# Prompt cross attention with token-major scores: a maximum subtracted, probabilities turned on TensorE

## The chip, the cores and the metric

The kernel runs on all 8 cores of one Trainium2 chip, the same program on each, with one prompt sequence and 16 sample sequences per core. Each core has TensorE (PE, its weight loads PEld), VectorE (DVE), ScalarE (ACT), GpSimd (POOL) and SyncE (SP, here only a DMA queue). The engines run independent instruction streams, each in its written order, and meet at semaphores. The metric is the device time in microseconds (us) of the slowest core, as the median of several runs.

## What is computed

One decoder layer: a retention branch, a convolution branch and a cross-attention branch, merged by sigmoid gates, then a feed-forward part. The change is in the cross attention of the prompt (q: 2048 tokens, 4 heads of 256; memory: 256 tokens):

```python
def _cross_attention(q, mem_k, mem_v):
    s = jnp.einsum('blhd,bnhd->bhln', q.astype(jnp.float32), mem_k.astype(jnp.float32)) * (XA_HEAD_DIM ** -0.5)
    p = jax.nn.softmax(s, axis=-1)
    o = jnp.einsum('bhln,bnhd->blhd', p, mem_v.astype(jnp.float32))
    return o.astype(q.dtype)
```

## The kernel before

A core takes its 2048 prompt tokens in two tiles (`u` = 0, 1) of 1024 tokens, `NC` = 8 chunks of 128. In each tile the stages follow one another: gated convolution, retention (q, k, v, g, s0 blocks), then the query stage treated here, then s2 (gate of the cross attention and its output), s1/co, out, and the feed-forward groups. The samples' work is woven into tile 0: `samples_at(it)` issues, at fixed step numbers, the update of a retention state (`s_state`: 8 small matmuls, then 4 of 256 columns; one state every third step of the query stage), later the samples' attention. A state's 512 KB come in by SP's queue into one of four buffers, ACT casts them, PE and DVE use and update them, SP stores them and then loads the next into a buffer that has become free. In tile 1 the query stage has no such work.

All waiting is written out. PE's stream is a list of groups; a PSUM bank is taken in a ring (`bank`), and its next user waits for the engine that read it. In tile 0 the ring has 6 banks in this stage, since one holds the samples' sums; in tile 1 it has 8. Rows of 512 words in SBUF (`ta`, four of them) are taken in turn as well (`row`).

The query stage before: 16 query groups (`qx`; line 463 of the profile, 8 matmuls of 512 columns each) give the transposed queries `qxT`, for j = 0, 1 (two heads each), m = 0 to 3 (column block) and hf = 0, 1 (token half). DVE copies each group to bf16 (L1864). The scores are made transposed, memory tokens on the partitions: `scores(h, i)` (L939) multiplies keys `kTm` by 512 tokens of `qxT`, two matmuls per bank, 16 banks per tile. Eight of these stand one behind each query group of j = 1, and eight stand together at the end. ACT exponentiates each bank (L1375, 128x512, no maximum subtracted) straight into `eT`, which is the stationary operand of the output products (L974, 257 columns: the last column of `vaug` is one and gives the sum). DVE divides by that sum and multiplies by the gate (L1877, L1884). The s2 stage alternates a gate group (`token_group`, L463; its sigmoid on ACT at L1384) with the two output products of a chunk. In tile 0 a group of 32 small matmuls for the samples' queries (`s_columns`) stands behind each half.

Weights come in blocks of 1024x512 by POOL's queue into four buffers; the next load waits for the last group that used its buffer.

## Time and profile before

| | us |
|---|---|
| median of 3 runs (1640.74 to 1647.97) | 1645.51 |
| the profiled execution, its own time | 1648.06 |
| its span on the slowest core (core 0) | 1646.5 |
| spans of the 8 cores | 1630.8 to 1646.5 |
| PE busy on core 0 | 1471.7 (89%) |
| DVE busy | 805.3 (49%) |
| ACT busy | 593.4 (36%) |
| POOL busy | 558.9 (34%) |

The profile is of one execution, on its slowest core. Busy time is time in which an instruction runs. Matmuls are pipelined, so that one that is shown with 380 ns may be followed by the next 216 ns after its start; the pace is read from the starts. PEclk is the granted clock of TensorE as a share of 2.4 GHz, so 0.50 is 1.2 GHz. "idle before" is how long an engine did nothing before an instruction, with the instruction that released it. The query stage lies at 384 us to 428 us in tile 0 and at about 1212 us to 1248 us in tile 1; s2 follows it up to 467 us and 1284 us.

### The profile page before, as it was taken

How to read it: one execution, taken by the hardware profiler on the slowest of the kernel's cores; microseconds unless marked ns; L12 is line 12 of the kernel's file. 1: busy time of each engine (PE TensorE's matmuls, PEld its weight loads, DVE VectorE, ACT ScalarE, POOL GpSimd, SP SyncE). 2: the span in 40 equal slices, each digit the busy share in tenths (PEclk: the TensorE clock that was granted, in tenths of full speed). 3: DMA queues.
4: the chain of work that ended last, by engine and by line, in shares of the span. 5: the costliest groups of instructions: out<-in, count | busy, mean ns of one | idle time of the engine just before them, and what ended most of it. 6: DMA issues, size and time to landing. Idle time of an engine off the chain costs nothing.

```text
span 1646.5 us, 28836 instructions; the slowest of 8 cores (1630.8 to 1646.5 us)
## 1 busy us (share of the span) xinstructions
PE 1471.7 (89%) x9526; PEld 756.8 (46%) x9526; DVE 805.3 (49%) x1466; ACT 593.4 (36%) x990; POOL 558.9 (34%) x590
## 2 busy tenths in 40 slices
PE   2897879998996778999989898979899998999998
PEld 1455335454553343444444465444445544444443
DVE  2455385654552353444445455766464335434345
ACT  4221156473431144333344311475744214312112
POOL 2664236552342210011023575447543431000001
PEclk9899989998998979999999999989999998999999
DMA  9574843746696859998996774244537246555332
GB/s 226 104 148 75 134 90 53 127 79 135 137 229 132 192 150 194 163 169 158 172 199 164 167 132 84 61 91 77 91 60 127 39 69 130 97 77 77 53 51 109
DMA packets 168631, 198.60 MB, mean 121 GB/s; under 512 B 7662, under 2 KB 152302, under 8 KB 168314
## 3 DMA queue, kind: packets, MB, share of 16 engines
q0 software_dynamic: 92544, 106.31, 44.1%
q1 hardware_dynamic: 75946, 90.45, 18.3%
q8 instruction: 84, 1.38, 0.4%
q14 instruction: 57, 0.47, 0.1%
HBM read 265.68 MB, written 39.31 MB: 185 GB/s over the span
## 4 chain that ended last, share of the span: by engine, by line
PE 66%; DMA 14%; issue 6%; ACT 5%; DVE 5%; POOL 3%; SPq 1%; DVEq 0%; ACTq 0%; POOLq 0%
PE ps L463 55%; DMA S32s<-sret 6%; DMA wbuf<-w_in 4%; PE ps L740 3%; DMA zc<-scr_z 2%; DMA xin<-xp 2%; DVE td L1710 1%; ACT zT L1258 1%; PE ps L561 1%; ACT zp L1264 1%; PE ps L939 1%; ACT v_bf L1272 1%; PE ps L974 1%; PE ps L874 1%; POOL ta L2145 1%
## 5 line engine op out<-in xcount | busy, mean ns | idle before, releaser
L463 PE MATMUL ps<-actT,wbuf 128*128 128x512 bf16 x2304 | 531.4, 389 | 18.3 <-DMA wbuf<-w_in 11.4
L463 PE MATMUL ps<-wbuf,actT 128*128 128x512 bf16 x1536 | 358.7, 384 | 5.0 <-DVE actT L1922 2.2
L463 PEld LDWEIGHTS ps<-actT,wbuf 128*128 128x128 bf16 x2304 | 226.2, 100 | 297.0 <-issue 51.8
L463 PE MATMUL ps<-wbuf,rT 128*128 128x512 bf16 x1024 | 229.9, 382 | 0.2
L463 PEld LDWEIGHTS ps<-wbuf,actT 128*128 128x128 bf16 x1536 | 148.9, 99 | 174.6 <-issue 18.1
L1954 DVE SCALAR_TENSOR_TENSOR rT<-ps,ta 128x512 bf16<-128x512 f32 x128 | 88.5, 691 | 165.4 <-ACT ta L1428 165.4
L463 PEld LDWEIGHTS ps<-wbuf,rT 128*128 128x128 bf16 x1024 | 98.4, 98 | 117.6 <-issue 6.4
L1428 ACT ACTIVATE ta<-ps 128x512 f32<-128x512 f32 x128 | 76.4, 597 | 210.1 <-PE ps L463 209.3
L2081 POOL TENSOR_TENSOR Ab<-wtab,chant 128x1152 bf16<-128x1152 bf16 x64 | 133.8, 2124 | 51.4 <-PE ps L740 39.9
L1974 DVE TENSOR_TENSOR merged<-ps,merged 128x512 f32<-128x512 f32 x128 | 88.1, 690 | 113.3 <-PE ps L463 111.7
L1710 DVE TENSOR_TENSOR td<-ps,cs 128x512 f32<-128x512 f32 x128 | 79.7, 682 | 22.6 <-PE ps L463 17.2
L2025 POOL DMA_DIRECT2D wbuf<-w_dn x16 | 14.1, 884 | 186.4 <-PE ps L463 150.9
L2025 POOL DMA_DIRECT2D wbuf<-w_in x40 | 36.6, 917 | 119.4 <-PE ps L549 49.6
L740 PE MATMUL ps<-up,Ab 128*128 128x256 bf16 x576 | 68.7, 279 | 1.1 <-DVE gns L1636 0.6
L1903 DVE TENSOR_TENSOR td<-ps,ta 128x512 f32<-128x512 f32 x32 | 22.1, 691 | 96.8 <-PE ps L463 59.2
L2031 POOL TENSOR_SCALAR sml<-sml 128x1 f32<-128x1 f32 x50 | 12.2, 243 | 168.7 <-ACT xs L1086 129.8
L2145 POOL TENSOR_TENSOR ta<-ta,rowg 128x512 f32<-128x512 f32 x32 | 40.7, 1272 | 77.8 <-ACT ta L1319 37.4
L2186 POOL TENSOR_TENSOR mbf<-merged,td 128x512 bf16<-128x512 f32 x32 | 40.5, 1268 | 76.7 <-DVE td L1903 76.6
L1587 DVE TENSOR_TENSOR uc<-ps,ta 128x512 bf16<-128x512 f32 x32 | 34.4, 1075 | 59.7 <-ACT ta L1175 59.5
L474 PE MATMUL ps<-ident_b,xs 128*128 128x128 bf16 x272 | 26.4, 255 | 39.7 <-DVE xs L1462 39.7
L740 PEld LDWEIGHTS ps<-up,Ab 128*128 128x128 bf16 x576 | 56.5, 100 | 11.1 <-issue 1.6
L463 PE MATMUL ps<-wbuf,zT 128*128 128x512 bf16 x256 | 60.8, 381 | 0.0
(235 smaller groups left out, 1894.8 us busy)
## 6 DMA issues: line engine op xcount, KB each, us to landing
wbuf<-w_in POOLq DMA_DIRECT2D x40, 1024.0 KB, 15.1
S32s<-sret SPq DMA_DIRECT2D x32, 512.0 KB, 7.6
srs<-S32s SPq DMA_DIRECT2D x32, 512.0 KB, 6.6
wbuf<-w_up POOLq DMA_DIRECT2D x16, 1024.0 KB, 12.0
wbuf<-w_dn POOLq DMA_DIRECT2D x16, 1024.0 KB, 9.3
xin<-xp SPq DMA_DIRECT2D x24, 512.0 KB, 7.7
Kb<-ck POOLq DMA_DIRECT2D x16, 512.0 KB, 9.9
Vb<-cv POOLq DMA_DIRECT2D x16, 512.0 KB, 11.6
```

The source lines that it names most:

```text
L463: ins = pe.matmul(out, lhsT(kc), rhs(kc), start=kc == 0, stop=kc == 7)
L474: ins = pe.transpose(PSB[b][:, C(dc)], x[:, C(dc)], ident_b)
L740: ins = pe.matmul(PS[b][:, gi * NP:(gi + 1) * NP], a[:, 2 * gp + gi, m, :], us_[:, 2 * gp + gi, m:m + NP], start=m == 0, stop=m == MT - 1)
L1428: act.activation(t, PS[BANK[key]], AF.Square).then_inc(a_out.s, a_out.hit(*key))
L1587: dve.tensor_tensor(uc[cc % 2][:, :, hf * 128:(hf + 1) * 128], PS[BANK[key]].rearrange("p (n r) -> p r n", r=PH), t.rearrange("p (n r) -> ...
L1710: dve.tensor_tensor(r, p, t, ALU.mult).then_inc(d_out.s, d_out.hit(*k, i))
L1954: dve.scalar_tensor_tensor(rT[j // 2 % 2][:, j % 2 * 4 + m, H(hf)], PS[BANK[key]], 0.0, tar(key), ALU.is_gt, ALU.mult).then_inc(d_out.s, d ...
L1974: dve.tensor_tensor(x, PS[BANK[key]], x, ALU.add).then_inc(d_out.s, d_out.hit(*key))
L2025: pool.dma_start(out=wbuf[s], in_=wsrc(b), max_dma_last_dim=2048).then_inc(wcast[s].s, wcast[s].hit(b))
L2081: ins = pool.tensor_tensor(Ab[cc % 2][:, gi].rearrange("p m (c k) -> p (m c) k", k=32), wtab[:, g, :].unsqueeze(2).broadcast_to([128, MT * ...
L2145: pool.tensor_tensor(tar(key), tar(key), rowbt[:, H(j)], ALU.mult).then_inc(p_out.s, p_out.hit(*key))
L2186: pool.tensor_tensor(mbf[:, c, H(j)], merged[:, c, H(j)], tdr(key), ALU.add).then_inc(p_out.s, p_out.hit(*key))
```

## The change

The scores are made token by token: a unit k = 8 j + c is one chunk of 128 tokens with the two heads of j. Its scores are 4 matmuls of 256 columns into one bank, queries stationary and keys moving (L941 of the changed kernel). DVE takes the maximum of each head's 256 columns and multiplies it by -1/16 (`peak`: a tensor_reduce of 128x512 to 2 columns and a tensor_scalar of 2 columns). ACT exponentiates with this as bias, in two instructions of 256 columns, into a bf16 view of a `ta` row (L1390). PE turns the row back with 4 transposes of 128x128 (L952), and ACT copies the 512 turned columns to `eT` (L1398). The output products are as before, and need no row maximum, as their last column is made from the same probabilities.

The query groups run hf outside and m inside, so that units can start after the fourth: behind group `slot` stand the transposes of unit `slot - 6` and the scores of unit `slot - 4`. The units 12 to 15 follow the last group, and the transposes of units 14 and 15 stand behind the first two gate groups of s2. ACT and DVE have the matching orders. Three waits of POOL and SP that named the last score bank now name the scores of unit 15.

```diff
+    ta_b = [t.bitcast(BF16)[:, 0:512] for t in ta]
...
-    eT = [tile("eT%d" % h, [2, NT], BF16, at=r_at + 16384 + 4096 * h) for h in range(4)]
+    eT = tile("eT", [NH, 2, NT], BF16, at=r_at + 16384)
...
-            def scores(h, i):
-                n, hf = i // 2, i % 2
-                key = P + ("sx", h, n, hf)
+            def scores(k):
+                j, c = divmod(k, NC)
+                key = P + ("sx", k)
+                b, s, v = bank(key, a_out, *P, "px", k)
+                if v:
+                    pe.wait_ge(s, v)
+                pe.wait_ge(d_out.s, d_out.at(*P, "qx", j, 3, c // 4))
+                for hh in range(2):
+                    for e in range(2):
+                        ins = pe.matmul(PS[b][:, hh * NMEM:(hh + 1) * NMEM], qxT[j][:, 2 * hh + e, C(c)],
+                                        kTm[:, 2 * (2 * j + hh) + e, :], start=e == 0, stop=e == 1)
+                ins.then_inc(mm.s, mm.hit(*key))
+
+            def probs_T(k):
+                key = P + ("pT", k)
                 b, s, v = bank(key, a_out, *key)
                 if v:
                     pe.wait_ge(s, v)
-                pe.wait_ge(d_out.s, d_out.at(*P, "qx", h // 2, 2 * (h % 2) + 1, hf))
-                for e in range(2):
-                    ins = pe.matmul(PS[b], kTm[:, 2 * h + e, C(n)], qxT[h // 2][:, 2 * (h % 2) + e, H(hf)], start=e == 0,
-                                    stop=e == 1)
+                pe.wait_ge(a_out.s, a_out.at(*P, "px", k))
+                for i in range(4):
+                    ins = pe.transpose(PSB[b][:, C(i)], ta_b[row_of.get(("ta", P + ("px", k)), 0)][:, C(i)], ident_b)
                 ins.then_inc(mm.s, mm.hit(*key))
 
             for j in range(2):
                 blk = P + ("qx", j)
                 w = wblock(blk)
-                for m in range(4):
-                    for hf in range(2):
+                for hf in range(2):
+                    for m in range(4):
+                        slot = 8 * j + 4 * hf + m
                         key = P + ("qx", j, m, hf)
                         b, s, v = bank(key, d_out, *key)
                         if v:
                             pe.wait_ge(s, v)
                         group8(PS[b], lambda kc: w[:, kc, C(m)], lambda kc: actT[:, kc, H(hf)]).then_inc(mm.s, mm.hit(*key))
                         last_of[blk] = key
-                        if j == 1:
-                            scores(m // 2, 2 * (m % 2) + hf)
+                        if slot >= 6:
+                            probs_T(slot - 6)
+                        if slot >= 4:
+                            scores(slot - 4)
                         if u == 0:
-                            samples_at(8 * j + 2 * m + hf - N_QX)
+                            samples_at(slot - N_QX)
                 if u == 0:
                     s_columns(blk, ("s", "qx", j), (a_out, "s", "qx", j), actS)
-            for h in (2, 3):
-                for i in range(4):
-                    scores(h, i)
+            for k in range(12, 16):
+                probs_T(k - 2)
+                scores(k)
             for j in range(2):
                 for c in range(NC):
                     token_group("s2", j, c, (a_out, *P, "s2", j, c))
+                    if j == 0 and c < 2:
+                        probs_T(14 + c)
...
-                        pe.wait_ge(a_out.s, a_out.at(*P, "sx", h, 1, c // 4))
+                        pe.wait_ge(a_out.s, a_out.at(*P, "pT", NC * j + c))
                         for n in range(2):
-                            ins = pe.matmul(PS[b][:, 0:HD + 1], eT[h][:, n, C(c)], vaug[:, n, h, :], start=n == 0, stop=n == 1)
+                            ins = pe.matmul(PS[b][:, 0:HD + 1], eT[:, h, n, C(c)], vaug[:, n, h, :], start=n == 0, stop=n == 1)
...
-            if u == 0:
-                for n in range(N_QX // 2):
-                    samples_at(n - N_QX)
-            for h, i in [(h, i) for h in range(NH) for i in range(4)]:
-                if u == 0 and i == 0 and h % 2 == 0:
-                    s_queries(h // 2)
-                if u == 0 and h < 2:
-                    samples_at(4 * h + i - N_QX // 2)
-                key = P + ("sx", h, i // 2, i % 2)
+            def probs(k):
+                key = P + ("px", k)
+                t, s, v = row("ta", key, mm, *P, "pT", k)
+                p = ta_b[row_of["ta", key]]
+                act.wait_ge(s, v)
+                act.wait_ge(d_norm.s, d_norm.at(*P, "nm", k))
+                for hh in range(2):
+                    q = 48 + 2 * (k % 2) + hh
+                    ins = act.activation(p[:, hh * NMEM:(hh + 1) * NMEM], PS[BANK[P + ("sx", k)]][:, hh * NMEM:(hh + 1) * NMEM],
+                                         AF.Exp, scale=1.0 / 16.0, bias=sml[:, q:q + 1])
+                ins.then_inc(a_out.s, a_out.hit(*key))
+
+            def probs_turned(k):
+                j, c = divmod(k, NC)
+                key = P + ("pT", k)
                 act.wait_ge(mm.s, mm.at(*key))
-                act.activation(eT[h][:, i // 2, H(i % 2)], PS[BANK[key]], AF.Exp, scale=1.0 / 16.0).then_inc(
+                act.activation(eT[:, 2 * j:2 * j + 2, :, C(c)],
+                               PSB[BANK[key]][:, 0:512].rearrange("p (h n t) -> p h n t", h=2, n=2), AF.Copy).then_inc(
                     a_out.s, a_out.hit(*key))
+
+            for slot in range(16):
+                if slot >= 6:
+                    probs_turned(slot - 6)
+                if slot >= 4:
+                    probs(slot - 4)
+                if u == 0:
+                    samples_at(slot - N_QX)
+                    if slot % 8 == 7:
+                        s_queries(slot // 8)
+            for k in range(12, 16):
+                probs_turned(k - 2)
+                probs(k)
...
+                    if j == 0 and c < 2:
+                        probs_turned(14 + c)
...
+            def peak(k):
+                dve.wait_ge(mm.s, mm.at(*P, "sx", k))
+                mx = sml[:, 44 + 2 * (k % 2):46 + 2 * (k % 2)]
+                dve.tensor_reduce(mx, PS[BANK[P + ("sx", k)]].rearrange("p (h n) -> p h n", h=2), mybir.AxisListType.X,
+                                  ALU.max).then_inc(d_norm.s, d_norm.hit(*P, "mx", k))
+                dve.wait_ge(d_norm.s, d_norm.at(*P, "mx", k))
+                if k >= 2:
+                    dve.wait_ge(a_out.s, a_out.at(*P, "px", k - 2))
+                dve.tensor_scalar(sml[:, 48 + 2 * (k % 2):50 + 2 * (k % 2)], mx, -1.0 / 16.0, None, ALU.mult).then_inc(
+                    d_norm.s, d_norm.hit(*P, "nm", k))
+
             for j in range(2):
-                for m in range(4):
-                    for hf in range(2):
+                for hf in range(2):
+                    for m in range(4):
+                        slot = 8 * j + 4 * hf + m
                         key = P + ("qx", j, m, hf)
                         dve.wait_ge(mm.s, mm.at(*key))
                         dve.tensor_copy(qxT[j][:, m, H(hf)], PS[BANK[key]]).then_inc(d_out.s, d_out.hit(*key))
+                        if slot >= 4:
+                            peak(slot - 4)
                         if u == 0:
-                            samples_at(8 * j + 2 * m + hf - N_QX)
+                            samples_at(slot - N_QX)
+            for k in range(12, 16):
+                peak(k)
...
-                pool.wait_ge(mm.s, mm.at("p", 0, "sx", 3, 1, 1))
+                pool.wait_ge(mm.s, mm.at("p", 0, "sx", 15))
...
-                sp.wait_ge(mm.s, mm.at(*P, "sx", 3, 1, 1))
+                sp.wait_ge(mm.s, mm.at(*P, "sx", 15))
```

PE in tile 0, end of the query stage, before: `L463 ... actS` is the samples' query group, `L939` the scores, `wbuf0` the first gate group of s2.

```order
L463 MATMUL ps4<-actT_107,wbuf3_106 128x512 x8
L939 MATMUL ps5<-qxT0_138,kTm_162 128x512 x2
L463 MATMUL ps0<-actS_69,wbuf3_106 128x64 x32
L939 MATMUL ps1<-qxT1_139,kTm_162 128x512 x2
L939 MATMUL ps2<-qxT1_139,kTm_162 128x512 x2
L939 MATMUL ps3<-qxT1_139,kTm_162 128x512 x2
L939 MATMUL ps4<-qxT1_139,kTm_162 128x512 x2
L939 MATMUL ps5<-qxT1_139,kTm_162 128x512 x2
L939 MATMUL ps0<-qxT1_139,kTm_162 128x512 x2
L939 MATMUL ps1<-qxT1_139,kTm_162 128x512 x2
L939 MATMUL ps2<-qxT1_139,kTm_162 128x512 x2
L463 MATMUL ps3<-wbuf0_103,actT_107 128x512 x8
```

PE there now (`L952` transposes, `L941` scores, `L464` the groups):

```order
L464 MATMUL ps2<-actS_69,wbuf3_106 128x64 x32
L952 MATMUL ps3<-ident_b_44,ta2_85 128x128 x4
L941 MATMUL ps4<-kTm_159,qxT1_139 128x256 x4
L952 MATMUL ps5<-ident_b_44,ta3_86 128x128 x4
L941 MATMUL ps0<-kTm_159,qxT1_139 128x256 x4
L952 MATMUL ps1<-ident_b_44,ta0_83 128x128 x4
L941 MATMUL ps2<-kTm_159,qxT1_139 128x256 x4
L952 MATMUL ps3<-ident_b_44,ta1_84 128x128 x4
L941 MATMUL ps4<-kTm_159,qxT1_139 128x256 x4
L464 MATMUL ps5<-wbuf0_103,actT_107 128x512 x8
L952 MATMUL ps0<-ident_b_44,ta2_85 128x128 x4
L991 MATMUL ps1<-vaug_160,eT_140 128x257 x2
```

Behind the samples' group there are now four pairs of transposes and scores, where eight scores stood; the next transposes stand behind the first gate group.

ACT at the same place before (`L1375` exponentials, `L1362` the samples' queries):

```order
L1375 ACTIVATE eT1_141<-ps5 128x512
L1362 ACTIVATE qxTs_65<-ps0 128x256
L1375 ACTIVATE eT2_142<-ps1 128x512
L1375 ACTIVATE eT2_142<-ps2 128x512
L1375 ACTIVATE eT2_142<-ps3 128x512
L1375 ACTIVATE eT2_142<-ps4 128x512
L1375 ACTIVATE eT3_143<-ps5 128x512
L1375 ACTIVATE eT3_143<-ps0 128x512
L1375 ACTIVATE eT3_143<-ps1 128x512
L1375 ACTIVATE eT3_143<-ps2 128x512
```

ACT there now (`L1390` exponentials, `L1398` copies of turned probabilities, `L1421` the first sigmoid of s2):

```order
L1379 ACTIVATE qxTs_65<-ps2 128x256
L1398 ACTIVATE eT_140<-ps3 128x4x128
L1390 ACTIVATE ta0_83<-ps4,sml_70 128x256 x2
L1398 ACTIVATE eT_140<-ps5 128x4x128
L1390 ACTIVATE ta1_84<-ps0,sml_70 128x256 x2
L1398 ACTIVATE eT_140<-ps1 128x4x128
L1390 ACTIVATE ta2_85<-ps2,sml_70 128x256 x2
L1398 ACTIVATE eT_140<-ps3 128x4x128
L1390 ACTIVATE ta3_86<-ps4,sml_70 128x256 x2
L1421 ACTIVATE ta0_83<-ps5 128x512
L1398 ACTIVATE eT_140<-ps0 128x4x128
```

Where exponentials of whole banks followed one another, a copy of unit k - 2 now stands ahead of the two exponentials of unit k.

PE in the middle of the query stage of tile 0, before, one round of three groups (`L549` and `L561` are a sample's state):

```order
L463 MATMUL ps2<-actT_107,wbuf3_106 128x512 x8
L939 MATMUL ps3<-qxT0_138,kTm_162 128x512 x2
L463 MATMUL ps4<-actT_107,wbuf3_106 128x512 x8
L939 MATMUL ps5<-qxT0_138,kTm_162 128x512 x2
L463 MATMUL ps0<-actT_107,wbuf3_106 128x512 x8
L939 MATMUL ps1<-qxT0_138,kTm_162 128x512 x2
L549 MATMUL ps6<-qTs_61,Sbfs0_52 128x4 x8
```

and now:

```order
L464 MATMUL ps1<-actT_107,wbuf3_106 128x512 x8
L952 MATMUL ps2<-ident_b_44,ta3_86 128x128 x4
L941 MATMUL ps3<-kTm_159,qxT0_138 128x256 x4
L464 MATMUL ps4<-actT_107,wbuf3_106 128x512 x8
L952 MATMUL ps5<-ident_b_44,ta0_83 128x128 x4
L941 MATMUL ps0<-kTm_159,qxT0_138 128x256 x4
L464 MATMUL ps1<-actT_107,wbuf3_106 128x512 x8
L952 MATMUL ps2<-ident_b_44,ta1_84 128x128 x4
L941 MATMUL ps3<-kTm_159,qxT0_138 128x256 x4
```

Each query group is followed by one unit's transposes and another unit's scores.

## Rows read from the trace of the kernel before

**Rows 1.** Page of the profile: busy time and share of the span

```profile
PE 1471.7 (89%) x9526; PEld 756.8 (46%) x9526; DVE 805.3 (49%) x1466; ACT 593.4 (36%) x990; POOL 558.9 (34%) x590
```

**Rows 2.** Busy time of PE in two stretches (us, busy, instructions, PEclk, DMA)

```profile
1240.00:1250.00 10.00, 10.00 (x50) 1.00 0.52 113
410.00:420.00 10.00, 10.00 (x56) 1.00 0.60 170
```

**Rows 3.** PE in order of time, tile 1 (start us, us, instruction, count)

```profile
1242.30 1.89 PE L463 MATMUL ps<-actT,wbuf 128*128 128x512 bf16 x8
1244.03 4.05 PE L939 MATMUL ps<-qxT,kTm 128*128 128x512 bf16 x18
1247.91 1.89 PE L463 MATMUL ps<-wbuf,actT 128*128 128x512 bf16 x8
1249.64 0.60 PE L974 MATMUL ps<-vaug,eT 128*128 128x257 bf16 x4
1250.08 1.89 PE L463 MATMUL ps<-wbuf,actT 128*128 128x512 bf16 x8
```

**Rows 4.** PE in order of time, tile 0, second s2 step (in brackets idle before)

```profile
432.62 0.34 PE L549 MATMUL ps<-qTs,Sbfs 128*128 128x4 bf16 x8 [0.45 <-ACT Sbfs L1126]
```

**Rows 5.** PE in order of time, tile 0, the samples' queries

```profile
423.28 1.10 PE L463 MATMUL ps<-actS,wbuf 128*128 128x64 bf16 x32
```

**Rows 6.** PE in order of time, retention stage of tile 0

```profile
252.50 0.39 PE L837 MATMUL ps<-ident_b,kT 128*128 128x128 bf16 x4
252.72 0.39 PE L845 MATMUL ps<-qT,kT 128*128 128x128 bf16 x4
```

**Rows 7.** DVE in order of time, the last query copy of tile 1

```profile
1244.30 0.69 DVE L1864 CAST qxT<-ps 128x512 bf16<-128x512 f32 x1 [1.47 <-PE ps L463]
```

**Rows 8.** DVE in order of time, the maximum of one sample sequence

```profile
672.40 0.41 DVE L1538 TENSOR_REDUCE sml<-ps 128x1 f32<-128x256 f32 x1
672.92 0.15 DVE L1541 TENSOR_SCALAR sml<-sml 128x1 f32<-128x1 f32 x1
```

**Rows 9.** DVE in order of time, a state's update in the query stage

```profile
406.46 1.28 DVE L1532 SCALAR_TENSOR_TENSOR S32s<-S32s,ps 128x512 f32<-128x512 f32 x2 [0.24 <-PE ps L561]
```

**Rows 10.** DVE groups by line and shape (busy us, mean ns)

```profile
L1798 DVE TENSOR_REDUCE st<-yvs 128x16 f32<-128x512 f32 x1 | 1.0, 1005 | 0.0
```

**Rows 11.** ACT groups by line and shape (busy us, mean ns)

```profile
L1126 ACT ACTIVATE Sbfs<-S32s 128x1024 bf16<-128x1024 f32 x32 | 33.5, 1051 | 56.0 <-DMA S32s<-sret 46.8 <-PE ps L549 9.2
...
L1138 ACT ACTIVATE e_s<-ps,sml 128x256 f32<-128x256 f32 x16 | 7.5, 467 | 19.8 <-DVE sml L1541 19.8
```

**Rows 12.** ACT in order of time, tile 1, exponentials and first sigmoid

```profile
1244.72 4.52 ACT L1375 ACTIVATE eT<-ps 128x512 bf16<-128x512 f32 x9 [1.56 <-PE ps L939]
1249.88 1.28 ACT L1384 ACT_TABLE_LOAD   x1 [0.65 <-PE ps L463]
1251.18 0.60 ACT L1384 ACTIVATE ta<-ps 128x512 f32<-128x512 f32 x1
```

**Rows 13.** ACT in order of time, a pair of 256-column reads of PSUM

```profile
222.47 0.81 ACT L1272 ACTIVATE v_bf<-ps,cvt 128x256 bf16<-128x256 f32 x2
```

**Rows 14.** Chain that ended last, at a state of a sample (start us, us)

```profile
530.11 1.07 ACT Sbfs L1126
...
531.31 0.35 PE ps L549 x8
```

**Rows 15.** PE in order of time, end of tile 1's output stage

```profile
1391.26 1.01 PE L474 MATMUL ps<-ident_b,xs 128*128 128x128 bf16 x8 [1.99 <-DVE xs L1462]
1392.07 8.12 PE L463 MATMUL ps<-actT,wbuf 128*128 128x512 bf16 x26
```

**Rows 16.** PE in stretches, same place

```profile
1391.00:1394.00 3.00, 2.74 (x13) 0.50 0.00 0
```

**Rows 17.** PE in order of time, tile 0's last down products

```profile
868.61 0.27 PE L597 MATMUL ps<-ident_b,p_s 128*128 128x128 bf16 x2 [2.12 <-DVE p_s L1548]
```

**Rows 18.** Who waited for whom, PE, tile 0 from 380 us to 900 us

```profile
PE ps L549 <- ACT Sbfs L1126: 44.2, 10, 14.2
```

2 lines of the change are left out of this document (1 added, 1 removed).

## Prediction, made before the changed kernel ran

> **What bounds the kernel now.** I read the page first: PE is busy for 89% of the span, DVE for 49%, ACT for 36% [rows 1]. Then the busy time of PE over the query stage itself, because the average hides stages with other limits: in both tiles PE is busy for all 10.00 of 10 us, at a granted clock of 1.00 [rows 2]. PE in order of time shows why: a group of eight 512-column matmuls starts 1.73 us after the one before it (1242.30 to 1244.03), and the 18 score matmuls from 1244.03 to 1247.91 take 3.88 us, 0.216 us each [rows 3]. No score or output product waits for another engine, except once: the state in the second s2 step of tile 0 waits 0.45 us for its cast on ACT, which comes late behind the exponentials [rows 4]. So each column added to PE in this stage is added to the time, DVE and ACT have room, and nothing on PE is there to be won. What DVE and ACT get matters only where PE must wait for it.
>
> **PE's added work.** The scores keep their columns: 32 units of 4 x 256 for 32 banks of 2 x 512. Four matmuls of 257 columns take 0.44 us (1249.64 to 1250.08) and two of 512 take 0.43 us [rows 3], so this is worth nothing to 0.3 us in all; I take 0. New are 4 transposes per unit. The four at 252.50 are followed by the next instruction at 252.72, 0.22 us later [rows 6]. 32 units x 0.22 = **7.0 us**, with no cover, as PE has no gap here.
>
> The Trainium skill ("TensorE: Matmul & The Clock Gate", Back-to-back issue gap) gives 81 ns as the sustained pace of 128-column matmuls that each load their own weights. The trace speaks for 55 ns (0.22 / 4). By the page's figure the term would be 10.4 us.
>
> **The chain of one unit.** Scores end at 0. DVE starts 0.27 us later, as the query copy at 1244.30 does after its group's end at 1244.03 [rows 3, 7]. No row shows a maximum over 512 columns: the one over 256 takes 0.41 us [rows 8], the copy of 512 from PSUM 0.69 us [rows 7], and a strided sum over 512 takes 1.00 us [rows 10]. A maximum reads PSUM in order like the first two, so I take 0.69 and keep 1.00 as upper end. Then 0.11 us, and 0.15 us for the multiplication [rows 8]: the bias is there at 1.22. From ACT's cast to PE is 0.14 us (530.11 + 1.07 to 531.31) [rows 14], and I take the same from DVE to ACT, so ACT starts at 1.36. A pair of 256-column reads takes 0.81 us with 0.485 us for the last, so they start 0.33 us apart [rows 13]; one exponential of this kind takes 0.47 us [rows 11]: the pair is done at 2.16, and PE may start the transposes at **2.30 us**.
>
> Within the stage the transposes stand two groups later: 1.73 + 0.22 + 0.43 + 1.73 = 4.11 us after the scores' end. 1.8 us are to spare, and 0.5 us for the first unit of a tile, ahead of which ACT loads its table (1.28 us, and the next activation starts 1.30 us after the load's start) [rows 12]. Per unit DVE has 0.69 + 0.69 + 0.26 = 1.6 us and ACT 0.5 (the copy of turned columns, paced as the nine exponentials, 4.52 us less 0.60 over 8) + 0.66 = 1.2 us of work [rows 12] in a round of 2.38 us. In tile 0 each third round has a state: the two updates take DVE 1.28 us more [rows 9], with a masked copy behind them, and the cast takes ACT 1.05 [rows 11]. The state's own matmuls lengthen that round on PE too. DVE falls behind by some tenths and catches up in the next round. I cost the middle of the stage at **0**; the cover is the 1.8 us.
>
> The Trainium skill ("ScalarE: Activation LUTs", What ACT_TABLE_LOAD costs) counts 2.66 us for a switch of sets, a drain included. The two rows just named show 1.30. By the page's figure the first unit would be ready at 4.96 instead of 4.11, and PE would stand 0.85 us in each tile, 1.7 us in all.
>
> **The end of the stage.** Here the cover is gone. After the last query group come transposes 10, scores 12, transposes 11, scores 13, and so on: 0.65 us of PE work per unit, against a chain of 2.30. In tile 1, with 0 at the end of scores 11: PE works to 0.65 and waits until 2.30 for unit 11 (1.65 us). ACT is free at 2.02, copies unit 10 until 2.52 and exponentiates unit 12 until 3.32; PE, done at 2.95, waits until 3.46 (0.51). It does scores 14 until 4.11. Scores 13 ended at 2.95, so their bias is there at 4.17, ACT is done at 5.11, PE waits until 5.25 (1.14). From then on nothing waits: unit 14's transposes come after a gate group of 1.73 us. Sum **3.3 us**. In tile 0 the samples' query group stands ahead of this and fills part of the first wait with 0.93 us (1.10 as shown [rows 5], less the 0.16 by which a shown end runs over the next start, 1.89 against 1.73 in [rows 3]), while its copy (256 columns, 0.33 us) delays ACT: 0.72 + 0.85 + 0.80 = **2.4 us**. If a maximum takes 1.00 us, the first and last wait of each tile grow by 0.31: 1.3 us more.
>
> In s2 of tile 0 the state of the second step waits for a cast that is queued on ACT behind more: unit 15's exponentials end their turn at 7.9, then the table load (1.3), a sigmoid and a copy (0.5 each), the cast (1.05) and 0.14 make 11.4. PE asks at 5.90 + 2 x (1.73 + 0.22 + 0.44) = 10.7, so it waits 0.7 us instead of 0.45 [rows 4]: **+0.2 us**. The rest of s2 keeps its order.
>
> **The clock.** While PE waits thrice within 5.3 us it may lose its clock. At the end of tile 1's output stage, two waits of 1.69 and 1.99 us with eight transposes between them are followed by a granted clock of 0.50, and 26 matmuls that need 5.8 us at the pace above take 8.12 [rows 15, 16]. One wait of 2.12 us at 868.61, in dense work, leaves it at full speed, since the two transposes there still take 0.27 us together [rows 17]. Tile 1's end (2.0 us of work in 5.25) looks like the first; tile 0's (2.9 us of work in the same time, after dense work) is nearer to the second. A fall costs 0 if it comes on waits alone and up to 2.7 us (8.12 less 5.8, and 0.4 on the eight transposes). I take **2.0 us for tile 1 and 0 for tile 0**.
>
> **Other queues.** No transfer is added. POOL's first key loads and SP's load of the samples' rows wait for unit 15's scores where they waited for the last bank: the same place in the program, a few us later, and their users are stages away. Weight buffers are freed by the same groups. The states' stores follow DVE's update, which stands behind a maximum now, under 1 us later; a load has three states of room in this stage.
>
> **Sum.** 7.0 + 3.3 + 2.4 + 0.2 + 2.0 = 14.9 us. On the profiled execution: span 1646.5 to 1661.4, own time 1648.1 to 1663. The median of the three runs is 2.6 us lower than the profiled one, so I forecast 1645.5 + 14.9 = **1660.5**.
>
> **Rivals.**
> Both ends lose the clock and the maximum takes 1.00 us: 7.0 + 5.7 + 1.3 + 0.2 + 5.4 = 19.6, 1665. For it speaks that transposes and short matmuls are all that PE has there.
> The middle doesn't fit in tile 0: DVE's state update ahead of the next copy and maximum, and six banks, could hold PE in each of five state rounds, by about 1 us each (the lag of DVE beyond the 1.8 us of cover, taken as most of one pair of updates, 1.28): 1660.5 + 5 = 1665.5. Against it speaks the 1.8 us.
> Transposes run at 81 ns each: 1660.5 + 3.4 = 1664. That is the skill's figure; [rows 6] speak against it.
> **Not slower:** tile 0 is held by its state loads later on. From 380 to 900 us PE waits 44.2 us in 10 pieces for the cast of a state that SP loaded [rows 18]. If these loads finish at a time that the DMA engines set, and not PE, tile 0's 3.5 + 2.4 + 0.2 = 6.1 us vanish into those waits; if tile 1 keeps its clock too, 3.5 + 3.3 = 6.8 us stay: 1652.3, within the noise. It decides in this way if these waits sum to 38 us or less in the new trace. Against it: such a load is issued by SP only after DVE's update of the state before, which follows PE's products, so the loads shift with PE.
> **Faster:** the same mechanism beyond that, loads that meet less other traffic because they come later; 23 of the 44 us would have to go.
>
> **Numbers.** The forecast 0.50 (1655 to 1666), both clocks 0.17, the middle 0.10, 81 ns 0.05, not slower 0.14, faster 0.02, other 0.02. What a measurement of this kernel can tell from no change is about 0.5%, 8.2 us: faster 0.02, same 0.15, slower 0.83. The range that holds 8 in 10 reaches from below 1652, with the runs' spread of a few us, to 1665.5 with the same: 1650 to 1671.
>
> **What would show it.** L952 four in 0.22 us among dense work; PE idle ahead of L952 at 1.65, 0.5 and 1.1 us in tile 1's end and under 1 us thrice in tile 0's; no idle time ahead of L952 or L941 in the middle; a granted clock below 1.00 behind tile 1's end only; the tensor_reduce at 0.69 us; the waits for states at 44 us or a little more, not 38. I am wrong if PE shows a new wait behind DVE in the middle, or if s2 in tile 0 starts 8 us late and the feed-forward stage does not.

## The result, and the profile after

The changed kernel takes **1670.16 us** (median of 4 runs, 1666.19 to 1670.81), the kernel before beside it 1643.12 us (4 runs, 1639.29 to 1647.97): a ratio of 1.0158, 95% interval 1.0123 to 1.0192, so about 26 us more (the means of these runs give this ratio; the medians are 27.0 us apart). Executions in which one die ran at a lower clock are left out of every ratio here, and every profile shown is of an execution without it. In its profiled execution the span is 1668.5 us, own time 1670.38. The forecast was 1660.5 us with a range of 1650 to 1671. In this section and the next, line numbers are those of the kernel named; the changed kernel's are L941 for the scores, L952 for the transposes, L1390 for the exponentials, L1398 for the copy of the turned probabilities, L1901 and L1906 for the maximum and its scaling.

Page of the changed kernel, to set beside [rows 1]:

```profile
span 1668.5 us, 29412 instructions; the slowest of 8 cores (1649.3 to 1668.5 us)
PE 1470.0 (88%) x9562; PEld 769.3 (46%) x9718; DVE 832.0 (50%) x1530; ACT 618.9 (37%) x1054; POOL 558.6 (33%) x590
```

PE's busy time is what it was, though it has 128 transposes and 64 score matmuls more and the span is 22 us longer. The count of rows grew by only 36, so some short records are missing, and the total doesn't tell work from waits. To see where the time went, I took from each trace the start of a few instructions that stand in both programs (the product of the samples with their keys ahead of tile 0's query stage, first and last `ox` product, last convolution matmul, first and last transpose of the keys) and set down the stretches between them, on every core of one profiled execution. The medians of eight cores, in us:

| stretch | before | changed | banks back | cast first | no maximum | transposes twice | both edits |
|---|---|---|---|---|---|---|---|
| tile 0, query stage, to first `ox` | 44.9 | 56.9 | 56.7 | 50.8 | 50.2 | 59.3 | 50.6 |
| tile 0, first to last `ox` | 37.6 | 38.2 | 38.2 | 38.2 | 37.9 | 38.0 | 38.2 |
| last `ox` to last norm transpose, tile 0 | 405.3 | 404.1 | 404.2 | 403.5 | 406.7 | 405.1 | 405.4 |
| tile 1, last convolution to keys' first transpose | 61.3 | 65.7 | 61.9 | 65.6 | 65.3 | 65.6 | 62.0 |
| tile 1, query stage, keys' last transpose to first `ox` | 44.7 | 52.7 | 52.7 | 52.7 | 50.4 | 55.5 | 52.7 |

(The third row is the sum of two stretches' medians, and between the cores of one kernel it differs by 6 to 10 us, so a difference of 1 or 2 us in it says nothing.) The stretches of the first, fourth and fifth row differ by at most 1.4 us between cores of one kernel, so a microsecond can be read from them, where the time of a whole run scatters by several. They give +12.0, +0.6, -1.2, +4.4 and +8.0 us. The stretches left out of the table add 1.6 us. That is 25 of the 26 us; what lies ahead of tile 0's query stage is the same code in both, and its start differs by core and execution (375 to 387 us before, 374 to 383 after).

Two places in time order on core 0 show the forecast's steps. First tile 1's last groups (PE; start us, us, instruction, count, idle before), to set beside [rows 3]:

```profile
1263.79 0.39 PE L952 MATMUL ps<-ident_b,ta 128*128 128x128 bf16 x4
1264.01 0.60 PE L941 MATMUL ps<-kTm,qxT 128*128 128x256 bf16 x4
1264.45 0.39 PE L952 MATMUL ps<-ident_b,ta 128*128 128x128 bf16 x4
1264.89 0.60 PE L941 MATMUL ps<-kTm,qxT 128*128 128x256 bf16 x4
1266.83 0.38 PE L952 MATMUL ps<-ident_b,ta 128*128 128x128 bf16 x4 [1.34 <-ACT ta L1390]
...
1268.04 0.38 PE L952 MATMUL ps<-ident_b,ta 128*128 128x128 bf16 x4 [0.37 <-ACT ta L1390]
...
1269.89 0.38 PE L952 MATMUL ps<-ident_b,ta 128*128 128x128 bf16 x4 [1.02 <-ACT ta L1390]
```

In dense work four transposes take 0.22 us (1263.79 to 1264.01) and the four matmuls of a unit's scores 0.44. At the end PE waits three times ahead of the transposes, 2.73 us in all by "idle before". By the starts the waits cost more, because the shown end of a matmul runs over the next start: scores are followed by transposes after 1.94, 0.96 and 1.61 us in place of 0.44, which is 3.2 us in all.

The granted clock there (stretch, its length, busy time and count of PE, PEld, DVE, ACT and POOL, clock, DMA share, GB/s), after the same for the start of tile 0's middle:

```profile
400.00:405.00 5.00, 4.80 (x28) 2.51 (x29) 2.23 (x4) 1.10 (x4) 0.00 (x0) 0.66 0.36 108
405.00:415.00 10.00, 9.89 (x98) 6.12 (x98) 6.77 (x13) 5.66 (x12) 0.00 (x0) 1.00 0.24 75
...
1257.00:1273.00 16.00, 13.11 (x100) 8.10 (x100) 9.37 (x20) 11.03 (x26) 0.00 (x0) 1.00 0.07 13
```

On core 0 it stays at 1.00 at tile 1's end, and falls where I had not looked, at 400 to 405 us. At tile 1's end it also stays on five of the other cores. On cores 5 and 6 it falls there, behind the same first wait of 1.34 us. Core 6 (PE alone):

```profile
1264.00:1267.00 3.00, 2.14 (x15) 0.58 0.00 0
```

Their last stretch of the table is 53.4 and 53.6 us where the six others have 52.6 or 52.7.

Then tile 0, PE again, where before nothing waited but the one state of [rows 4]:

```profile
400.20 0.34 PE L550 MATMUL ps<-qTs,Sbfs 128*128 128x4 bf16 x8 [2.37 <-ACT Sbfs L1143]
400.47 0.61 PE L562 MATMUL ps<-v_s,khs 64*128 64x256 bf16 x4
401.01 3.15 PE L464 MATMUL ps<-actT,wbuf 128*128 128x512 bf16 x8
403.96 0.63 PE L952 MATMUL ps<-ident_b,ta 128*128 128x128 bf16 x4
...
419.72 0.34 PE L550 MATMUL ps<-qTs,Sbfs 128*128 128x4 bf16 x8 [0.78 <-ACT Sbfs L1143]
...
428.64 0.34 PE L550 MATMUL ps<-qTs,Sbfs 128*128 128x4 bf16 x8 [0.78 <-ACT Sbfs L1143]
...
434.23 0.38 PE L952 MATMUL ps<-ident_b,ta 128*128 128x128 bf16 x4 [0.62 <-ACT ta L1390]
...
435.82 0.38 PE L952 MATMUL ps<-ident_b,ta 128*128 128x128 bf16 x4 [0.77 <-ACT ta L1390]
...
437.28 0.38 PE L952 MATMUL ps<-ident_b,ta 128*128 128x128 bf16 x4 [0.62 <-ACT ta L1390]
...
443.71 0.34 PE L550 MATMUL ps<-qTs,Sbfs 128*128 128x4 bf16 x8 [0.46 <-ACT Sbfs L1143]
```

Three states in the middle now wait for their cast, 3.93 us together, and behind the first the eight matmuls of a group take 3.15 us instead of 1.89. All eight cores show these three waits, within 0.01 us. The three at the end are 2.01 us by "idle before" and 2.5 by the starts. The wait of 0.46 us is the one of [rows 4], no longer than before. ACT in time order tells why the first cast is late:

```profile
396.98 1.28 ACT L1390 ACT_TABLE_LOAD   x1 [15.39 <-DVE sml L1906]
398.27 0.84 ACT L1390 ACTIVATE ta<-ps,sml 128x256 bf16<-128x256 f32 x2
399.00 1.05 ACT L1143 ACTIVATE Sbfs<-S32s 128x1024 bf16<-128x1024 f32 x1
399.95 0.84 ACT L1390 ACTIVATE ta<-ps,sml 128x256 bf16<-128x256 f32 x2
```

ACT did nothing for 15.39 us, standing at the first unit's exponentials until DVE had the maximum. Its table load came only after that, and the cast of a state stood behind both. That state was long in SBUF: experiment three casts it ahead, at once behind the state before, some 15 us before the table load.

The other new wait of the changed kernel is behind tile 1's convolution, at the first q group:

```profile
1028.79 2.29 PE L741 MATMUL ps<-up,Ab 128*128 128x256 bf16 x16
1036.16 10.05 PE L464 MATMUL ps<-actT,wbuf 128*128 128x512 bf16 x38 [5.08 <-DVE yvs L1728]
...
1237.98 0.60 PE L941 MATMUL ps<-kTm,qxT 128*128 128x256 bf16 x4 [0.91 <-DVE qxT L1915]
```

The last row is tile 1's first score product, which waits for DVE's copy of the queries. DVE in time order, just ahead of it: it comes from the samples' gating to five copies in a row.

```profile
1233.47 1.97 DVE L1893 TENSOR_TENSOR mgT<-mgT,gns 128x128 f32<-128x128 f32 x4
1235.36 3.07 DVE L1915 CAST qxT<-ps 128x512 bf16<-128x512 f32 x5
```

New steps on DVE and ACT, by line and shape (busy us, mean ns), against [rows 10, 11]:

```profile
L1901 DVE TENSOR_REDUCE sml<-ps 128x2 f32<-128x512 f32 x32 | 22.1, 691 | 4.7 <-PE ps L941 4.7
L1906 DVE TENSOR_SCALAR sml<-sml 128x2 f32<-128x2 f32 x32 | 5.4, 170 | 5.3 <-DVE sml L1901 4.5 <-ACT ta L1390 0.2 <-ACT eT L1398 0.2
```
```profile
L1390 ACT ACTIVATE ta<-ps,sml 128x256 bf16<-128x256 f32 x64 | 26.8, 471 | 19.7 <-DVE sml L1906 18.4 <-PE ps L952 1.0
L1398 ACT ACTIVATE eT<-ps 128x512 bf16<-128x512 bf16 x32 | 19.2, 599 | 8.2 <-PE ps L952 8.2
```

And the waits for states from 380 to 900 us, against [rows 18]:

```profile
PE ps L550 <- ACT Sbfs L1143: 48.2, 12, 15.0
```

### The profile page after: what moved, and what is told of

Its sections match the earlier page's. It is cut to its first block, busy times and chain, and to the rows that moved or that the text cites. A ratio compares the mean times of both kernels' runs of the same rounds, so it can differ in the third digit from the quotient of the medians.

```text
span 1668.5 us, 29412 instructions; the slowest of 8 cores (1649.3 to 1668.5 us)
## 1 busy us (share of the span) xinstructions
PE 1470.0 (88%) x9562; PEld 769.3 (46%) x9718; DVE 832.0 (50%) x1530; ACT 618.9 (37%) x1054; POOL 558.6 (33%) x590
## 3 DMA queue, kind: packets, MB, share of 16 engines
q8 instruction: 85, 1.39, 0.3%
## 4 chain that ended last, share of the span: by engine, by line
PE 70%; DMA 10%; DVE 7%; issue 6%; ACT 4%; POOL 2%; SPq 1%; DVEq 0%; ACTq 0%; POOLq 0%
PE ps L464 58%; DMA S32s<-sret 4%; DMA wbuf<-w_in 4%; PE ps L741 3%; DVE td L1749 1%; DMA zc<-scr_z 1%; PE ps L562 1%; DMA xin<-xp 1%; PE ps L875 1%; PE ps L991 1%; DVE yv L1734 1%; PE ps L574 1%; ACT Sbfs L1143 1%; ACT v_bf L1289 1%; POOL ta L2200 1%
## 5 line engine op out<-in xcount | busy, mean ns | idle before, releaser
L464 PE MATMUL ps<-actT,wbuf 128*128 128x512 bf16 x2236 | 523.7, 389 | 24.2 <-DMA wbuf<-w_in 8.1
L464 PEld LDWEIGHTS ps<-actT,wbuf 128*128 128x128 bf16 x2304 | 226.0, 100 | 294.2 <-issue 52.5
L464 PE MATMUL ps<-wbuf,actT 128*128 128x512 bf16 x1481 | 350.7, 384 | 9.2 <-DVE actT L1977 2.6
L464 PEld LDWEIGHTS ps<-wbuf,actT 128*128 128x128 bf16 x1536 | 148.6, 99 | 174.7 <-issue 18.2
L464 PE MATMUL ps<-wbuf,rT 128*128 128x512 bf16 x995 | 226.4, 381 | 2.1 <-issue 0.5
L464 PEld LDWEIGHTS ps<-wbuf,rT 128*128 128x128 bf16 x1024 | 98.3, 98 | 117.6 <-issue 6.5
L1626 DVE TENSOR_TENSOR uc<-ps,ta 128x512 bf16<-128x512 f32 x32 | 34.4, 1075 | 59.9 <-ACT ta L1192 59.7
L464 PE MATMUL ps<-wbuf,zT 128*128 128x512 bf16 x254 | 60.6, 380 | 0.1
```

The costliest lines, as they stand in the source:

```text
L464: ins = pe.matmul(out, lhsT(kc), rhs(kc), start=kc == 0, stop=kc == 7)
L1626: dve.tensor_tensor(uc[cc % 2][:, :, hf * 128:(hf + 1) * 128], PS[BANK[key]].rearrange("p (n r) -> p r n", r=PH), t.rearrange("p (n r) -> ...
```

## The experiments

All times below are given as ratios to the kernel before, run on the same chip in turn; the changed kernel's is 1.0158, against runs of the kernel before of its own. Its interval is 5.6 us to either side, so the ratios alone do not settle differences of 3 to 6 us between two kernels. Such differences rest on the stretches of the table, and the ratios only agree with them.

### One: the banks set back

The change takes one bank more per unit (for the turned probabilities), 16 in a tile. The q groups of tile 1 take their banks modulo 7, and 16 modulo 7 is 2: the first of them lands on `ps6` and not on `ps4`. `ps6` holds the samples' convolution sums.

```diff
             ring["ids"] = SIX if u else ALL
+            if u:
+                ring["i"] -= 16
             glu(0)
```

> The changed kernel with one line more: at the start of tile 1 the counter that hands out the PSUM banks is set back by 16, so that from there on each key gets the bank that it has in the kernel before. Ring theory: the change takes 16 more banks from the counter in each tile, and so the first group of q behind tile 1's convolution lands on bank ps6, which the samples' convolution sums hold until VectorE has taken them (PE idle 5.1 us in the changed kernel against 1.4 us before, on all eight cores). By it the wait falls back to about 1.4 us and the kernel is 4 to 5 us faster than the changed one (about 1665.5 us if that one takes 1670). Rival, VectorE late: the wait is long because VectorE itself comes later to the samples' sums; then the bank's number does not matter, the wait stays at 4 to 5 us at its place or at the group that takes the bank, and the time is within 1 us of the changed kernel's. Second rival: the gain is taken back in tile 1 by another wait on a bank, and the first ox product of tile 1 is not earlier by more than 1 us.

Measured: 1.0136 [1.0108, 1.0164], some 3.6 us less than the changed kernel. The stretch behind the convolution is 61.9 us, 3.8 less, a little under the 4 to 5 us expected; everything else in the table stays. The wait is where it was in the kernel before:

```profile
1029.38 3.62 PE L464 MATMUL ps<-actT,wbuf 128*128 128x512 bf16 x16
1034.41 7.93 PE L464 MATMUL ps<-actT,wbuf 128*128 128x512 bf16 x36 [1.41 <-DVE yvs L1730]
```

Two groups (16 matmuls) pass before the one that waits, and it waits 1.41 us. DVE has taken the sums about 5 us after the convolution's end (1029.38 to 1034.41), as in the kernel before; only the bank's number decides who waits for it.

### Two: the same shift in the kernel before

```diff
             ring["ids"] = SIX if u else ALL
+            if u:
+                ring["i"] += 16
             glu(0)
```

> The kernel before, with one line: at the start of tile 1 the counter that hands out PSUM banks goes 16 further, as it stands in the changed kernel. Nothing else is changed: no maximum, no transpose. Ring theory: the first group of q behind tile 1's convolution now takes the bank of the samples' convolution sums, PE is idle about 5 us there (1.4 us in the kernel before), and the stretch from the convolution's last matmul to the first transposes of the keys grows by 3.6 to 4.5 us: the kernel is about 4 us slower than before. Rival: the wait came from what the change does to VectorE or to the time of arrival; then the wait stays at 1.4 us and the time is that of before within 1 us.

Measured: 1.0020 [1.0002, 1.0037], about 3.3 us. The stretch grows from 61.3 to 64.9 us, and PE shows the wait, without a maximum or a transpose in the program:

```profile
1019.76 15.61 PE L463 MATMUL ps<-actT,wbuf 128*128 128x512 bf16 x64 [4.86 <-DVE yvs L1691]
```

With the first experiment this settles it from both sides: 3.6 to 3.8 us of the loss come from the count of banks, not from what is done in them.

### Three: the cast ahead of the exponentials

```diff
                 if slot >= 6:
                     probs_turned(slot - 6)
+                if u == 0:
+                    samples_at(slot - N_QX)
                 if slot >= 4:
                     probs(slot - 4)
                 if u == 0:
-                    samples_at(slot - N_QX)
                     if slot % 8 == 7:
```

> The changed kernel with ScalarE's order turned in each slot of tile 0's middle: the cast of the samples' state (line L1143) goes ahead of the exponentials of the unit four slots back, not behind them. Theory of the cast: in the changed kernel the state product of a slot waits for that cast (idle 2.37, 0.78, 0.78 and 0.46 us at 400 to 444 us on core 0), because the exponentials ahead of it wait for scores, maximum and scaling; before, they were ready. By it three of those waits fall to the 0.45 us that the kernel before has or to nothing, 3.5 to 4 us less, and the group of matmuls behind the first of them runs at full clock again (3.15 us back to 1.89 us for eight), 1 to 2 us: the kernel is 4.5 to 6 us faster than the changed one, and tile 0's ox products begin that much earlier. Rival, absorbed: tile 0 has a stretch at 592 to 885 us in which PE waits for states from memory, and what is won ahead of it is lost in it; then the ox products of tile 0 begin 5 us earlier but the last state product does not, and the time is within 1 us of the changed kernel's. Second rival: the exponentials come later and the transposes wait longer (4.7 us over 6 waits now), by as much as the cast saves; the ox products do not move.

Measured: 1.0122 [1.0102, 1.0143], some 5.9 us less than the changed kernel. Tile 0's query stage takes 50.8 us instead of 56.9. PE's states and waits in it, core 0:

```profile
388.56 0.34 PE L550 MATMUL ps<-qTs,Sbfs 128*128 128x4 bf16 x8
...
419.27 0.38 PE L952 MATMUL ps<-ident_b,ta 128*128 128x128 bf16 x4 [0.85 <-ACT ta L1390]
420.76 0.38 PE L952 MATMUL ps<-ident_b,ta 128*128 128x128 bf16 x4 [0.66 <-ACT ta L1390]
422.32 0.38 PE L952 MATMUL ps<-ident_b,ta 128*128 128x128 bf16 x4 [0.66 <-ACT ta L1390]
428.71 0.34 PE L550 MATMUL ps<-qTs,Sbfs 128*128 128x4 bf16 x8 [0.46 <-ACT Sbfs L1143]
```

No state of the middle waits (three rows like the first are left out). By the starts, the 6.1 us are 4.4 us of waits (3.9 by "idle before") and 1.7 us behind the first of them at the low clock (1.2 on the group, and the rest on the transposes and scores next to it). The transposes at the end wait 0.16 us more, which the second rival had feared in full. Nor is the gain absorbed: the long stretch to tile 0's last norm transpose is 403.5 us against 404.1, and the ratio falls by as much as the stage.

### Four: the maximum left out

VectorE's two steps per unit are gone and the exponentials wait for the scores:

```diff
-                act.wait_ge(d_norm.s, d_norm.at(*P, "nm", k))
+                act.wait_ge(mm.s, mm.at(*P, "sx", k))
...
-                                         AF.Exp, scale=1.0 / 16.0, bias=sml[:, q:q + 1])
+                                         AF.Exp, scale=1.0 / 16.0)
...
-                        if slot >= 4:
-                            peak(slot - 4)
...
-            for k in range(12, 16):
-                peak(k)
```

> The changed kernel without the maximum: VectorE's two steps per unit are left out and ScalarE's exponentials wait for the score product itself, with no bias (with these inputs the exponentials stay finite, as in the kernel before). The transposes and the copies stay, and so do the order of ScalarE and the banks. It parts the cost of turning the probabilities from that of the maximum. By the theory that I hold the maximum is worth its 0.86 us in the chain (0.69 + 0.17) at each place where PE stands at the end of that chain: waits at both ends shrink by 2 to 3 us of 4.7 us, waits for the cast by 1.5 to 3 us of 3.9 us, the clock's part by 0 to 2 us: 4 to 7 us faster than the changed kernel; what remains over the kernel before is 7 us of transposes, 4 to 5 us of the bank wait, and 3 to 5 us of waits. Rival, VectorE's load: the 27 us that VectorE spends on maxima in both tiles delay its other copies all through the stage; then the gain is over 8 us and the query copies land earlier all along. Rival, no part: the waits are set by the table load and by ScalarE's own queue; then under 1.5 us.

Measured: 1.0110 [1.0076, 1.0144], some 7.9 us less than the changed kernel. The query stages take 50.2 and 50.4 us: the maximum costs 6.7 us in tile 0 and 2.3 in tile 1, 9.0 in all. That is more than the 4 to 7 us I expected and has the size of the rival "VectorE's load", but not its sign. The copy of the queries starts 0.27 us behind its group's last matmul in both kernels, all through tile 0's stage (410.13 to 410.40 us in the changed kernel, 406.40 to 406.67 without the maximum), and tile 1's first score product waits 0.91 us in both. What I had put too low were the sums of waits and clock: on core 0 the waits for casts in the middle fall from 3.93 to 0.96 us and those at the ends from 4.74 to 0.92, and no group runs at the low clock, another 1.7 us. The waits at the end shrink (the first of each end to nothing) and so does the one for a cast:

```profile
398.04 0.34 PE L550 MATMUL ps<-qTs,Sbfs 128*128 128x4 bf16 x8 [0.96 <-ACT Sbfs L1143]
429.00 0.38 PE L952 MATMUL ps<-ident_b,ta 128*128 128x128 bf16 x4 [0.35 <-ACT ta L1389]
```

What is left over the kernel before, 5.3 and 5.7 us, is the turning with the waits that stay. The 0.91 us of tile 1's first score product stay too: they belong to the new order of the units, not to the maximum.

### Five: the transposes twice

```diff
-                for i in range(4):
+                for i in (0, 1, 2, 3, 0, 1, 2, 3):
```

> The changed kernel with each unit's four transposes issued twice, into the same bank, with the same result. It doubles the term that the forecast puts at 0.22 us a unit, 7.0 us for the 32 units. Theory of the slope: each further set costs PE 0.22 us wherever PE is never idle, so each tile's query stage grows by 16 x 0.22 = 3.5 us, less what falls into its last waits (up to 0.5 us), and the kernel is 5.5 to 7.5 us slower than the changed one where both are run. Rival, port: transposes cost more than their own rows show, because the score products behind them or the weights' load wait; then each stage grows by more than 5 us. Rival, slack: PE's waits on ScalarE take it in, and a stage grows by less than 2 us.

There is no ratio for this kernel, so it is read by its stages in one profiled execution of 1674.72 us: 59.3 and 55.5 us, +2.4 and +2.8. In dense work a set costs what the rows say:

```profile
1242.65 0.61 PE L952 MATMUL ps<-ident_b,ta 128*128 128x128 bf16 x8
1243.10 0.60 PE L941 MATMUL ps<-kTm,qxT 128*128 128x256 bf16 x4
```

Eight in 0.45 us, 56 ns each. 15 of a tile's 16 units are turned ahead of its first `ox` product, which would be 3.3 us. On core 0 the waits for ACT take in 0.9 us of that in tile 0 (those for casts fall from 3.93 to 3.47 us, those at the end from 2.01 to 1.57) and 0.2 in tile 1 (2.73 to 2.51), which leaves 2.4 and 3.1; a gap of 0.2 us that the changed kernel has in tile 1 (1264.45 to 1264.89, for four transposes) takes in the rest, as eight take 0.45 us there. The sum is 5.2 us, a little under what I expected; neither rival shows.

### Six: the end filled with gate groups, a first attempt

```diff
+            early = {12: 0, 13: 1} if u else {13: 0}
             for k in range(12, 16):
                 probs_T(k - 2)
                 scores(k)
+                if k in early:
+                    token_group("s2", 0, early[k], (a_out, *P, "s2", 0, early[k]))
```

(and these groups left out of the loop behind.)

> The changed kernel with the end of the middle filled: groups of the gate s2 (independent matmuls) go between the last score products, one behind unit 13 in tile 0, two behind units 12 and 13 in tile 1, in place of standing behind all scores. Theory of the chain: at the end PE waits for score product, maximum, scaling, exponentials, then transposes (idle 0.62 + 0.77 + 0.62 in tile 0 and 1.34 + 0.37 + 1.02 in tile 1, 4.7 us in all). With a group of about 1.7 us between, these waits fall to under 1 us in each tile, and the kernel is 3 to 5 us faster than the changed one. Rival, rate: ScalarE or VectorE is behind through the whole middle, and not only at its end; then the waits move to the next unit in line and the time changes by less than 1.5 us. Second rival: tile 0's half (2 us) is taken back by waits for states, so that only tile 1's half stays, 2 to 2.7 us.

Measured: 1.0203 [1.0181, 1.0225], slower than the changed kernel by some 7 us, which none of the three had. The stages take 59.7 and 56.2 us, +2.8 and +3.5. In tile 1 that includes a gate group more ahead of the first `ox` (1.7 us), so the last `ox` product tells more: it comes 4.5 us later in tile 0 and 4.9 in tile 1. PE on core 2:

```profile
436.05 0.38 PE L952 MATMUL ps<-ident_b,ta 128*128 128x128 bf16 x4 [1.55 <-ACT ta L1394]
439.29 1.02 PE L995 MATMUL ps<-vaug,eT 128*128 128x257 bf16 x4 [2.85 <-ACT ta L1425]
440.10 3.62 PE L464 MATMUL ps<-wbuf,actT 128*128 128x512 bf16 x8
...
1278.51 0.59 PE L952 MATMUL ps<-ident_b,ta 128*128 128x128 bf16 x4 [4.79 <-ACT ta L1425]
```

L1425 is the gate's sigmoid, which stands on ACT behind the last exponentials and the table load. A gate group put ahead holds its bank until then, and the ring brings that bank round while it is held: in tile 1 (8 banks) to the transposes of unit 14, in tile 0 (6 banks) to the first `ox` product. The waits of tile 1's end are gone, as expected, and one longer than all of them has come. In tile 0 the last wait ahead of the transposes has grown from 0.62 to 1.55 us, and behind the new wait of 2.85 us eight matmuls take 3.62 us, at a low clock.

### Seven and eight: both edits, and a second attempt at the end

Both edits are experiments one and three in one kernel.

> The changed kernel with both of the edits that made it faster one by one: the counter of the banks set back by 16 at the start of tile 1 (3.6 us less, from the stretch behind tile 1's convolution) and the cast of the samples' state ahead of the exponentials on ScalarE in tile 0 (6 us less, from tile 0's query stage). They lie in different tiles. Theory: they add, 9 to 10 us less than the changed kernel, about 1.010 of the kernel before. Rival: part of the cast's gain is lost to waits for states from memory in tile 0, differently from core to core, and the sum is 6 us or less (1.012 or more).

Measured: 1.0077 [1.0062, 1.0092], 1659.02 us in the median, where about 1.010 was expected. The stages keep both gains, 50.6 and 62.0 us, 10 us together. The ratios say 13 us; the 3 us more lie inside the interval of the changed kernel's ratio and show in no stretch. It is the fastest of the kernels with the change's full work. On top of it, in tile 1 alone, one gate group ahead:

```diff
+                if u and k == 13:
+                    token_group("s2", 0, 0, (a_out, *P, "s2", 0, 0))
             for j in range(2):
                 for c in range(NC):
-                    token_group("s2", j, c, (a_out, *P, "s2", j, c))
+                    if u and j == 0 and c < 2:
+                        token_group("s2", 0, c + 1, (a_out, *P, "s2", 0, c + 1))
+                    elif not (u and j == 0 and c == 2):
+                        token_group("s2", j, c, (a_out, *P, "s2", j, c))
```

> As the kernel with both edits (banks and cast), and one more, in tile 1 alone: one group of the gate s2 goes ahead, behind the scores of unit 13, and the ones behind it move up by one, so that before the last unit's transposes PE has one group more to do. It is the second attempt at the end of the middle: the first put two groups ahead and the bank of the first of them came round again at the last unit's transposes, whose sums ScalarE takes only behind its table load. Here the same bank comes round one key later, and by my count of keys it is again the last unit's transposes (8 keys on), but PE arrives there 1.7 us later than in the first attempt and so waits little. Theory: the stretch from the last transposes of the keys to the first ox product of tile 1 gets 1 to 2 us longer or shorter only by the group moved into it, and what counts is the stage's end: the waits of the last transposes (2.7 us in all) fall by 1 to 2 us, and tile 1's last ox product comes 1 to 2 us earlier against the keys' transposes than in the kernel with both edits. Rival: ScalarE's table load and first sigmoid set the end whatever stands on PE; then PE waits as long at the bank as it saves ahead of it, and the last ox product is not earlier.

Measured: 1.0113 [1.0082, 1.0143]. The stretch to the first `ox` stays 52.7 us, the one from first to last `ox` grows from 34.5 to 37.1. The rival holds, and more than holds (core 0):

```profile
1249.48 0.38 PE L998 MATMUL ps<-vaug,eT 128*128 128x257 bf16 x2
1252.44 0.59 PE L998 MATMUL ps<-vaug,eT 128*128 128x257 bf16 x2 [2.58 <-ACT ta L1429]
1252.82 3.30 PE L464 MATMUL ps<-wbuf,actT 128*128 128x512 bf16 x8
```

The group ahead takes away the waits of 0.37 and 1.02 us, PE reaches the bank of the first gate group 2.58 us before its sigmoid is done, and the group behind runs at the low clock (3.30 us, 1.41 more): 2.58 + 1.41 - 1.39 = 2.6 us, the growth of the two stretches together. (The group moved ahead fills the first stretch by about what its waits lose, and is missing in the second.) My count of keys was off: eight keys behind the moved group stands the second `ox` product, not a unit's transposes. By these rows this end is set by ACT's chain, exponentials and then a table load of 1.28 us, and not by PE's order; no run here takes the table load away.

### Nine and ten: is anything left in the banks

The counter 3 further ahead of tile 1's q groups, so that they run from `ps0` to `ps6`, in the kernel before and in the one with both edits:

```diff
             ring["ids"] = ALL
+            if u:
+                ring["i"] += 3
```

> The kernel before, with the counter of the PSUM banks 3 further from the q groups of tile 1 on, and the convolution ahead untouched. In the kernel before, the first q groups take ps4, ps5 and ps6, and the third waits 1.4 us for VectorE to take the samples' convolution sums out of ps6; now they take ps0 to ps6, and ps6 comes seventh, about 9 us later. Ring theory: the wait of 1.4 us is gone, the stretch from the convolution's last matmul to the keys' first transposes falls from 61.3 to about 60 us, and the time falls by 1 to 1.5 us, which is at the edge of what the runs can tell. Rival: the other banks are no more free (ps0 to ps3 hold convolution sums of the prompt), VectorE is behind as a whole, and the same wait comes back at another group; then the stretch stays within 0.4 us of 61.3 us.

> The changed kernel with the banks set back, the cast ahead of the exponentials, and the counter 3 further from the q groups of tile 1 on. It is to say whether anything of the loss is left to win by banks: by the ring theory the stretch from the convolution's last matmul to the keys' first transposes falls from 62.0 to about 60.6 us and nothing else moves (the query stages stay 50.6 and 52.7 us), about 1 us less than the kernel with both edits. Rival: in the stages behind, the shifted banks meet other holders, and the transposes or the ox products of tile 1 wait for one; then the query stage or the ox stage of tile 1 grows by as much as is won.

Measured: 0.9968 [0.9914, 1.0023] and 1.0155 [1.0080, 1.0230], both too wide for 1 us. The stretches tell: 61.5 us (61.3 before) and 62.1 (62.0). The samples' wait is gone in both, but another stands one group earlier. PE in the first of the two:

```profile
999.49 1.89 PE L463 MATMUL ps<-actT,wbuf 128*128 128x512 bf16 x8
1002.96 12.25 PE L463 MATMUL ps<-actT,wbuf 128*128 128x512 bf16 x56 [1.57 <-DVE accQ L1668]
```

The rival of the first run holds: the second group takes a bank that still holds convolution sums of the prompt, and waits 1.57 us for DVE to read them, where the third waited 1.41 us for the samples' sums. With both edits it is the same, 1.58 us. The later wait in this stretch, for `td`, is 3.05 us in the kernel before and 3.06 here, so it takes no part. The rival of the second run, a loss further on, does not show (50.8 and 52.6 us). Of the three phases that ran, the one of the kernel before and the one 3 further cost the same, and the one 16 further costs 3.6 us more; other phases were not tried.

## Why the prediction was right, and where it was not

The direction held, and 1670.16 us lies inside the range, 0.8 us from its end; the forecast's 14.9 us stand against 26 by the ratio, of which the stretches give 25. That it lies inside is in part luck. No outcome with a price of its own reached it: the forecast's band ended at 1666 us and the highest rival at 1665.5, and two steps put at nothing, the casts in the middle and the banks, cost 9.9 us together. Step by step:

- **Transposes, 7.0 us.** A set costs 0.22 us in dense work, as taken from [rows 6]. Doubling them adds 5.2 us, less than 7.0, because waits take in part of it. In the changed kernel the waits are summed separately, as what comes on top of this pace, so the term stays 7.0 us. The trace speaks once more against the 81 ns of the Trainium skill ("TensorE: Matmul & The Clock Gate", Back-to-back issue gap): 56 ns over eight in a row.
- **One unit's chain.** The maximum takes 691 ns (0.69 taken from the copy, 1.00 was the upper end), the scaling 170 (0.15), an exponential 471 (0.47), the copy 599 (0.60). Pricing the reduction by the nearest read of PSUM came out here.
- **End of the stage, 3.3 and 2.4 us.** Three waits each, in the place foretold. The forecast counted PE's work by its pace, so it is to be set against the starts: 1.50, 0.52 and 1.17 us in tile 1 (forecast 1.65, 0.51, 1.14) and 0.78, 0.92 and 0.78 in tile 0 (0.72, 0.85, 0.80), 3.2 and 2.5 us in all. This step held within 0.15 us a wait. By "idle before" the same waits read 2.73 and 2.01.
- **State in s2, +0.2 us.** 0.46 us against 0.45: nothing.
- **Clock, 2.0 us in tile 1.** Missed on core 0, the slowest, and on five others. On core 0 it stays at 1.00 over 1257 to 1273 us with 13.11 us of 16 busy. On cores 5 and 6 it falls where I expected it, and costs 0.8 to 0.9 us, not 2.0. The likeness to [rows 15, 16] was wrong: the waits there were 1.69 and 1.99 us with only eight transposes between, here 1.34 us and less, with matmuls between. Which of these differences mattered is not shown, and since cores with the same waits differ, the waits alone do not decide it. The first of the waits there, in the kernel before:

```profile
1388.67 0.61 PE L474 MATMUL ps<-ident_b,xs 128*128 128x128 bf16 x8 [1.69 <-DVE xs L1462]
```

- **Middle of the stage, 0 us.** This is the step that failed most. The spare 1.8 us per unit were counted for the transposes alone and they do hold there: no transpose waits in the middle. But ACT's order has another user, the cast of the samples' state. It stood behind exponentials that now wait for a maximum, and at the first unit also for a table load. PE asks for that cast a slot's scores later and has no such cover. That made 3.9 us of waits (4.4 by the starts), and with the clock behind the first, 6.1 us. I had asked only whether the cast delays the units, not whether the units delay the cast, though [rows 4] showed that very pair waiting. The rival "the middle doesn't fit in tile 0" had the place and the size (5 us), with another cause: no wait on a bank or on DVE's updates shows in the middle.
- **Other queues, 0 us.** Missed: I went through transfers and weight buffers and not through the banks. The 16 keys more per tile turn a ring whose phase mattered 600 us later: 3.6 to 3.8 us.
- **First scores of tile 1.** 0.91 us for DVE's copy (1.1 by the starts), priced nowhere. The new order starts the scores five query groups into the stage, the old one nine; DVE still has the samples' gating to finish there and copies the first queries late.
- **Not slower.** The waits for states sum to 48.2 us, not 38, and of them 3.9 are new. Tile 0's later part is 1.2 us shorter, which is within its scatter between cores. What is put ahead of it stays, and what is won ahead of it (experiment three) stays too.

Adding up, by the starts: 7.0 for transposes, 2.5 + 3.2 at the ends, 6.1 for the casts, 3.8 for the banks and 1.1 for the first scores are 23.7 us, of the 25. In tile 0's query stage 15 sets (3.3), the casts (6.1) and the end (2.5) make 11.9 of the 12.0 us, and in tile 1's 15 sets, the end (3.2), the first scores (1.1) and a gap of 0.2 us at 1264.45, where four transposes take 0.44 us, make 7.8 of the 8.0 us. Turned the other way round: 9.0 us for the maximum, 11.0 for turning and the new order, 0.6 on the `ox` products, 4.4 behind the convolution. Of these 4.4, 0.6 us stay when the banks are set back; two later waits of this stretch, on DVE and on ACT, are each 0.2 to 0.3 us longer on core 0 than in the kernel before, and why is open. So is the rest of a microsecond or so, which lies in stretches that differ between cores by more than that.

## What to carry to other kernels

When a step on an engine gets a later input, list everything that is queued behind it on that engine, not only what uses its result: here reordering two calls on ACT gave back 6 of 26 us. A shared ring of banks has a phase, so whoever adds keys to it moves every later user to another bank; look for the few banks that are held long, and set the count back if it has moved onto one of them, as experiment one did. Independent work did not fill a gap here, twice, because its own result is read behind the same gap: it holds a buffer that the ring wants before that. And a wait read as "idle before" is shorter than what it costs by the starts, here by 0.15 to 0.16 us each.

## What the runs showed of the hardware

In these traces the clock doesn't follow the sum of waits. One wait of 2.37 us, after dense work and followed by small products (eight of 4 columns and four of 256), was followed by a granted clock of 0.66 over 400 to 405 us on core 0, and on all eight cores the next group took 3.15 to 3.55 us instead of 1.89, where the 2.12 us of [rows 17] had left it alone; three waits of 1.34, 0.37 and 1.02 us within 5 us left it at 1.00 on six cores, while on cores 5 and 6 of the same execution it fell to about 0.6 over 3 us, behind the first of them; one of 2.58 us (experiment eight) cost 1.41 us on the next group of core 0, and on core 5 it cost nothing (35.5 us from first to last `ox` product, against 37.0 to 37.2 on the seven others). So one core alone does not tell what a wait does to the clock. The fall behind the 2.37 us cost 1.7 us in all.

The table load of ACT takes 1.28 us each time (2.6 us for two) and is not issued ahead of a wait: it began only when the first bias was there, after 15.39 us in which ACT was idle. The Trainium skill ("ScalarE: Activation LUTs", What ACT_TABLE_LOAD costs) counts 1283 ns for the load and about 1380 ns for a drain, 2.66 us for a switch. The trace agrees with the first and shows nothing of the second: behind the last exponentials of tile 1 in the changed kernel, which end at 1272.80 us on core 0, the load starts at 1272.82 and the next activation at 1274.11.
